# The last bank by halves of the tokens, and value products of two rounds together

### What is the reference?

```python
x = x + 0.5 * (1 + gate0) * swiglu(adaln(x), w_ffn1_in, w_ffn1_out)
h = adaln(x)
q, k, v, xc, gate_b, gate_c = split(h @ w_in)
y_attn = chunked_rel_attention(rms(q), rms(k), v, rel_bias)  # 8 heads; own chunk of 64 and the 8 before it
y_conv = gate_b * causal_depthwise_conv(gate_c * xc, w_conv, b_conv)
x = x + (1 + gate1) * (concat(rms(y_attn), rms(y_conv)) @ w_out)
x = x + 0.5 * (1 + gate2) * swiglu(adaln(x), w_ffn2_in, w_ffn2_out)
x = rms_norm(x, g_final)   # over the width, token by token
```

### What was edited?

In loop 2 of the mixer (`mx == 1`) the value products of rounds r-2 and r-1 are both issued in round r when r is even, behind that round's transposes and score products; odd rounds issue none, and the products of rounds 14 and 15 follow the loop. After the mixer's second half the steps that feed the next norm's input (`first_u`, `first_lo`, `first_hi`) of tiles 2 and 3 stand behind later updates of x. GpSimd's low splits of output weights (`out_lo`) wait for VectorE's convolution steps (`y_tmp`). At the end the last of the four banks is computed as two halves of 256 tokens in two banks, the first half's products ahead of the second's; update of x, square, sums, power, spread, final products and stores go by half, and stores take two tiles at a time. The stores' lines on the two issuing queues are left out of the diff.

```diff
@@ -1113,11 +1135,14 @@
                     power(NORM_CONV[mx])
                     y_sum(0)
                     conv_lo(0)
+                    pool.wait_ge(y_tmp, KA * mx + 2)
                     out_lo(0)
                     conv_lo(1)
+                    pool.wait_ge(y_tmp, KA * mx + 3)
                     out_lo(1)
                     y_sum(1)
                     conv_lo(2)
+                    pool.wait_ge(y_tmp, KA * mx + 4)
                     out_lo(2)
                     conv_lo(3)
                     out_lo(3)
...
@@ -1133,11 +1158,17 @@
             power(7)
             groups(1)
             power(8)
-            power(9)
-            pool.wait_ge(rstd_done, rstd_count(9))
-            for i, k in enumerate(FINAL_POOL):
-                pool.wait_ge(xg_done, i + 1)
-                nc.gpsimd.tensor_tensor(col(out_sb1, k * T, T), xt(1, k), col(rstd, T, T), ALU.mult).then_inc(out_rest, 1)
+            pool.wait_ge(bc_done, 9)
+            for e in range(HALVES):
+                pool.wait_ge(var_done, 10 + e)
+                nc.gpsimd.tensor_tensor(rinv[:, 2 * e:2 * e + 2], var[:, 2 * e:2 * e + 2], mhalf[:, 2 * e:2 * e + 2],
+                                        ALU.pow).then_inc(pow_done, 1)
+            pool.wait_ge(xg_done, len(FINAL_POOL))
+            for e in range(HALVES):
+                pool.wait_ge(rstd_done, rstd_count(9) + e)
+                for k in FINAL_POOL:
+                    nc.gpsimd.tensor_tensor(half_of(out_sb1, k, e), half_of(x, KD + k, e), half_of(rstd, 1, e),
+                                            ALU.mult).then_inc(out_rest, 1)
 
 
         @block.scalar
...
-                act.dma_start(out[KD + k], col(out_sb1, k * T, T)).then_inc(out_stored, 16)
+            def store_end(e, k, n, done, count):
+
+                act.wait_ge(done, count)
+                dst = out[bass.ds(KD + k, n), :, e * H:(e + 1) * H].rearrange("a p c -> p a c")
+                src = col(out_sb1, k * T, n * T).rearrange("p (a c) -> p a c", a=n)[:, :, e * H:(e + 1) * H]
+                act.dma_start(dst, src).then_inc(out_stored, 16)
+
+            def square_end(e):
+
+                act.wait_ge(xu_done, 28 * HALVES + e)
+                if e == 0:
+                    act.wait_ge(acc_done, end_acc())
+                nc.scalar.activation(half_of(sq, 0, e), half_of(x, KD + KH - 1, e), ACT.Square).then_inc(sq_done, 1)
+
+            def spread_end(e):
+
+                act.wait_ge(bc_done, 11 + 2 * e)
+                nc.scalar.copy(half_of(rstd, 1, e), bank[FINAL_COPY[e]][:, e * H:(e + 1) * H]).then_inc(rstd_done, 1)
 
             def first_part(m):
 
@@ -1420,6 +1464,10 @@
                 for e in range(KH):
                     if F == 0 and e < 2:
                         mix_hi(MX[0] + e)
+                    if F == 1 and e == KH - 1:
+                        square_end(0)
+                        square_end(1)
+                        continue
                     act.wait_ge(xu_done, 28 * F + 24 + e + 1)
                     square(xt(1, e), n1, KH + e)
                 if F == 0:
...
@@ -1770,10 +1818,12 @@
                     else:
                         for i in ((1, 2), (3,))[m] if m < 2 else ():
                             mix_hi(b + MIX_CHUNKS[mx] + KH + i)
-                        if m < KH:
+                        if m < 2:
                             first_hi(KH + m)
                         if m % 2:
                             in_hi(1, 0, m // 2)
+                        if m in (4, 5):
+                            first_hi(KH + m - 2)
                     act.wait_ge(x_done, CREDIT + KD * mx + m + 1)
                     square(xt(mx, m), NORM_OF_MIX[mx], m)
                     act.dma_start(xs[mx, :, m * T:(m + 1) * T], xt(mx, m)).then_inc(xs_out, 16)
@@ -1795,14 +1845,13 @@
                 t2_hi(1, k)
             groups(1)
             down(1)
-            act.wait_ge(bc_done, 11)
-            nc.scalar.copy(col(rstd, T, T), bank[SPREAD_BANK][:]).then_inc(rstd_done, 1)
-            store(KD)
-            store(KD + 2)
-            store_rest(0)
-            store(KD + 4)
-            store_rest(1)
-            act.wait_ge(out_stored, 16 * HALVES * KD)
+            spread_end(0)
+            store_end(0, 2, 2, out_done, KD + 4)
+            spread_end(1)
+            store_end(0, 6, 2, out_rest, 2)
+            store_end(1, 2, 2, out_done, KD + len(FINAL_DVE) + 4)
+            store_end(1, 4, 2, out_done, KD + 2 * len(FINAL_DVE))
+            act.wait_ge(out_stored, OUT_STORES)
 
 
         @block.vector
...
@@ -2264,10 +2313,9 @@
                     mix_lo(MX[0] + 2)
                     mix_lo(MX[0] + 3)
                 else:
-                    for e in range(KH):
+                    for e in range(KH - 1):
                         x_update(1, s, e)
-                        if e < KH - 1:
-                            add_square(n1, KH + e)
+                        add_square(n1, KH + e)
 
             dve.wait_ge(small_in, 16)
             nc.vector.tensor_scalar(qg[:], sm[:, SM_QG:SM_QG + 1], HD ** -0.5, None, ALU.mult)
@@ -2816,12 +2864,16 @@
                     else:
                         for i in ((1, 2), (3,))[m] if m < 2 else ():
                             mix_lo(b + MIX_CHUNKS[mx] + KH + i)
-                        if m < KH:
+                        if m < 2:
                             first_u(1, KH + m)
                             first_lo(1, KH + m)
                         x_out(m)
+                        if m in (3, 4):
+                            first_u(1, KH + m - 1)
                         if m % 2:
                             in_lo(1, 0, m // 2)
+                        if m in (3, 4):
+                            first_lo(1, KH + m - 1)
 
             mean(7)
             dve.wait_ge(xs_out, 16 * HALVES * KD)
@@ -2836,13 +2888,45 @@
             sums_t34(1, 0, KH)
             first_hid1(1)
             groups(1)
+            def x_end(e):
+
+                if e == 0:
+                    dve.wait_ge(fo_done, 3 * STEPS * HALVES + 1)
+                else:
+                    dve.wait_ge(w_used, FO[1] + OC * STEPS)
+                d = half_of(x, KD + KH - 1, e)
+                b = bank[END_BANK[e]][:, e * H:(e + 1) * H]
+                nc.vector.scalar_tensor_tensor(d, b, gate(2, KH - 1), d, ALU.mult, ALU.add).then_inc(xu_done, 1)
+
+            def mean_end(e):
+
+                dve.wait_ge(stat_mm, 10 + e)
+                if e == 0:
+                    dve.wait_ge(pow_done, 9)
+                nc.vector.tensor_scalar(var[:, 2 * e:2 * e + 2], bank[FINAL_BANK[e]][:, 0:2], 1.0 / D, EPS,
+                                        ALU.mult, ALU.add).then_inc(var_done, 1)
+
+            def final_end(e, i):
+
+                if i == 0:
+                    dve.wait_ge(bc_done, 10 + 2 * e)
+                k = FINAL_DVE[i]
+                nc.vector.scalar_tensor_tensor(half_of(out_sb1, k, e), half_of(x, KD + k, e),
+                                               sm[:, SM_GF + k:SM_GF + k + 1],
+                                               bank[FINAL_BANK[e]][:, e * H:(e + 1) * H],
+                                               ALU.mult, ALU.mult).then_inc(out_done, 1)
+
             down(1)
-            mean(9)
-            dve.wait_ge(bc_done, 10)
-            for k in range(KD):
-                if k not in FINAL_POOL:
-                    nc.vector.scalar_tensor_tensor(col(out_sb1, k * T, T), xt(1, k), sm[:, SM_GF + k:SM_GF + k + 1],
-                                                   bank[STAT_BANK[9]][:], ALU.mult, ALU.mult).then_inc(out_done, 1)
+            x_end(0)
+            mean_end(0)
+            x_end(1)
+            for i in range(EARLY_FINALS):
+                final_end(0, i)
+            mean_end(1)
+            for i in range(EARLY_FINALS, len(FINAL_DVE)):
+                final_end(0, i)
+            for i in range(len(FINAL_DVE)):
+                final_end(1, i)
 
 
         @block.tensor
@@ -2882,17 +2966,41 @@
                                           start=True, stop=True)
                 mm.then_inc(stat_mm, 1)
 
-            def last_stats(n):
-
-                pe.wait_ge(acc_done, norm_acc(n) + NORM_TILES[n])
-                for t in range(TT):
-                    nc.tensor.matmul(bank[STAT_BANK[n]][:, t:t + 1], acc[:, t * P:(t + 1) * P], one2[:, 0:1],
+            def end_stats(e):
+
+                dst = bank[FINAL_BANK[e]]
+                pe.wait_ge(acc_done, end_acc())
+                for t in range(2):
+                    a = (2 * e + t) * P
+                    nc.tensor.matmul(dst[:, t:t + 1], acc[:, a:a + P], one2[:, 0:1],
                                      start=t == 0, stop=False, skip_group_check=True)
-                pe.wait_ge(sq_done, norm_sq(n) + NORM_TILES[n])
-                for t in range(TT):
-                    mm = nc.tensor.matmul(bank[STAT_BANK[n]][:, t:t + 1], sq[:, t * P:(t + 1) * P], one2[:, 0:1],
```

(99 more changed lines are left out.)

### Where does the old version spend its time?

How to read it: one execution, slowest core, us unless ns; L and a number is a source line. 1 busy time by engine, 2 the same in 40 slices (tenths; PEclk the granted TensorE clock), 3 DMA queues, 4 the chain that set the end, 5 groups by cost and what they waited for, 6 DMA issues and landing times.

```text
span 1774.5 us, 21883 instructions
## 1 busy us (share of the span) xinstructions
PE 1743.6 (98%) x8580; PEld 1433.9 (81%) x8580; DVE 1172.7 (66%) x1358; ACT 696.9 (39%) x899; POOL 504.2 (28%) x284
## 2 busy tenths in 40 slices
PE   6999999999999999999999999999999999999997
PEld 5888888888888888886788878888888888888886
DVE  7988776666786674647865685685444445477656
ACT  4443232333443443326444384443333333434342
POOL 1045555664100000304410241334454334210000
PEclk9999999999999999999999999999999999999999
DMA  9046655556867225431344312313233333575633
GB/s 357 30 146 224 213 188 172 171 195 224 324 234 254 83 90 190 165 120 37 103 141 147 117 51 69 112 58 120 89 92 98 104 108 131 205 281 207 223 92 113
DMA packets 86965, 269.66 MB, mean 152 GB/s; under 512 B 8288, under 2 KB 8416, under 8 KB 85344
## 3 DMA queue, kind: packets, MB, share of 16 engines
q1 hardware_dynamic: 82704, 260.94, 43.6%
q10 hardware_dynamic: 4176, 7.60, 1.1%
HBM read 215.55 MB, written 52.95 MB: 151 GB/s over the span
## 4 chain that ended last, share of the span: by engine, by line
PE 86%; issue 6%; DVE 4%; DMA 1%; ACT 1%; POOL 1%; DVEq 0%; SPq 0%; ACTq 0%; POOLq 0%
PE quad L2858 12%; PE quad L2859 12%; PE quad L2860 12%; PE pair L2858 10%; PE pair L2859 10%; PE pair L2860 10%; PE quad L2852 3%; PE quad L2854 3%; PE quad L2853 3%; PE pair L2852 2%; PE pair L2853 2%; PE pair L2854 2%; PE quad L3269 1%; PE pair L3313 1%; DMA raw<-w_mix 1%
## 5 line engine op out<-in xcount | busy, mean ns | idle before, releaser
L2858 PE MATMUL quad<-cb,w_hi 128*128 128x512 f32 x528 | 205.5, 389 | 0.6 <-DVE w_lo L1820 0.6
L2859 PE MATMUL quad<-cb,w_hi 128*128 128x512 f32 x528 | 205.4, 389 | 0.0
L2860 PE MATMUL quad<-cb,w_lo 128*128 128x512 f32 x528 | 205.4, 389 | 0.0
L2858 PE MATMUL pair<-h_hi,w_hi 128*128 128x512 f32 x428 | 167.1, 390 | 0.7 <-DVE x L2736 0.7
L2860 PE MATMUL pair<-h_hi,w_lo 128*128 128x512 f32 x428 | 166.6, 389 | 0.0
L2859 PE MATMUL pair<-h_lo,w_hi 128*128 128x512 f32 x428 | 166.5, 389 | 0.0
L2858 PE MATMUL quad<-h_hi,w_hi 128*128 128x512 f32 x396 | 155.0, 392 | 2.1 <-DVE h_lo L1957 2.1
L2859 PE MATMUL quad<-h_lo,w_hi 128*128 128x512 f32 x396 | 154.8, 391 | 0.0
L2860 PE MATMUL quad<-h_hi,w_lo 128*128 128x512 f32 x396 | 154.7, 391 | 0.0
L946 POOL TENSOR_TENSOR rinv<-var,mhalf 128x4 f32<-128x4 f32 x10 | 13.8, 1377 | 484.9 <-DVE var L1860 484.9
L1830 DVE TENSOR_TENSOR w_lo<-a,w_hi 128x1024 fp32r<-128x1024 f32 x84 | 97.3, 1158 | 81.3 <-ACT w_hi L1205 81.2
(11 more groups left out here) (362 smaller groups left out, 4111.4 us busy)
## 6 DMA issues: line engine op xcount, KB each, us to landing
raw<-hs SPq DMA_DIRECT2D x70, 512.0 KB, 3.7
ada_w<-w_ada SPq DMA_DIRECT2D x56, 512.0 KB, 4.2
raw<-w_mix SPq DMA_DIRECT2D x46, 512.0 KB, 3.7
hs<-tt SPq DMA_DIRECT2D x20, 1024.0 KB, 6.5
a<-w_f1o SPq DMA_DIRECT2D x30, 512.0 KB, 6.5
a<-w_f2o SPq DMA_DIRECT2D x30, 512.0 KB, 5.7
ga<-w_f1i SPq DMA_DIRECT2D x22, 512.0 KB, 4.4
ua<-w_f1i SPq DMA_DIRECT2D x22, 512.0 KB, 4.5
```

What stands on the lines that cost most here:

```text
L2858: nc.tensor.matmul(dst, lh, rh, start=first, stop=False, skip_group_check=True)
L2859: nc.tensor.matmul(dst, lh, rl, start=False, stop=False, skip_group_check=True)
L2860: return nc.tensor.matmul(dst, ll, rh, start=False, stop=False, skip_group_check=True)
```

### What were the times without the change?

| what | before |
|---|---|
| time, median of 3 runs | 1776.32 us (1775.92 to 1776.57) |
| the profiled execution, its own time | 1776.31 us |
| span of its trace | 1774.5 us |
| TensorE (PE) busy | 1743.6 us, 98% |
| VectorE (DVE), ScalarE (ACT), GpSimd (POOL) busy | 66%, 39%, 28% |
| PE busy in loop 2, 1025 to 1050 us and 1050 to 1070 us | 23.93 of 25 us, 18.76 of 20 us |
| DVE and ACT busy from 1025 to 1050 us | 20.76 us, 20.10 us |
| PE waits for score steps (`nmax`), whole run | 2.8 us in 7 waits |
| PE waits for the last updates of x after the mixer | 0.7 us |
| transposes of one round (1053.20 to 1053.96 us) | 0.76 us |

### What happened to the run time?

Change in run time: +0.77%.

The changed kernel takes 1789.99 us (median of 4 runs, 1789.09 to 1790.6) against 1776.12 us before: 13.9 us longer, a ratio of 1.0077 with a 95% interval from 1.0064 to 1.0089. The span of its trace is 1788.8 us, 14.3 us more than before, and the mean granted clock 0.996.

A forecast was written before the change was run, and what follows sets the result against it. The prediction took TensorE to bound the kernel. From 1776.3 us it added 11 for loop 2 and took off 2.5 for the end and 0.5 for x updates and splits: 1784 us, range 1774 to 1791.

The forecast's parts named there:

- TensorE is the bound and VectorE runs in step with it: Kernel and loop 2: TensorE bounds both; in loop 2 VectorE keeps step, needing 1.5 us score steps and 1.0 us copies.
- The cycle of score steps, score products, value products, copies, score steps, copies, 8.0 us for two rounds: Loop 2: copies wait for value products behind score products; 7.6 us plus hand-offs gives 8.0; six pairs of rounds add 8 us.
- the 6.7 of the prediction: Loop 2 before the change: two rounds of TensorE's transposes, score products and value products take 6.7 us.
- Row and convolution steps, 3 us: Loop 2, even rounds: seven VectorE steps of 0.7 us each, hidden before, now partly add, say 3 us.
- Loop 2, 11 us: Loop 2 of the mixer: becomes 11 us longer, from the two-round cycle (8 us) and row and convolution steps (3 us).
- The end, 2.5 us: Kernel's end: first half's update, statistics and part of its final products run under second half's products; 2.5 us shorter.
- Splits (GpSimd's low parts of the output weights) and order of x updates together, 0.5 us at most: Order of x updates and splits: saves 0.5 us at most, since TensorE waits 0.7 us there.
- The strongest way to the other side: Loop 2: score steps in hand shorten copies' wait, loop unchanged, end gives 4 us: 1772 us; faster by over 0.2% had 0.15.

### Why was the prediction right, and where its terms were not?

The prediction was slower, 1784 us with a range of 1774 to 1791; measured were 1789.99 us, near the range's upper end: 13.9 us more than before, where 8 were forecast.

The main cause: issuing the value products of two rounds in every second round costs 18.8 us. With the old order of the value products and all else changed the kernel took 4.9 us less than before, where the changed kernel took 13.9 us more. The copies' wait for late value products, with the low clock that followed, is 12.8 us of it; three parts can be told apart.

- **The overwritten buffer, about 9 us.** Copies of round r write the buffer that the value products of round r-2 read. Once those stood behind round r's score products, VectorE waited 24.1 us for them in seven rounds, where it had waited for none before. With value products that read other data, so that no copy had to wait, 12.8 of the 18.8 us went; that takes the low clock away as well, which is the second part, and 12.8 - 3.8 is left for this one.
- **The low clock, about 4 us.** TensorE's waits were followed by three stretches of about 3 us at a granted clock of 0.50 (1.2 GHz); forty value products took 3.42 us in one of them and 2.40 at full clock. Thirty unused transposes put into the waits kept the clock at 1.00, and the kernel became 3.8 us faster for more work; three stretches of the loop became 1.5 us shorter each.
- **What stays without the copies' wait, about 6 us.** With value products that read other data the kernel still lost 6.0 us to the old order; TensorE's waits for score steps, copies and the last row step were 7.6 us there against 2.0. The loss stands in the three pairs of rounds with a row step (1.1 to 1.7 us each) and in the loop's first and last rounds. Pairs of rounds without a row step lost nothing (6.61 us against 6.67), so rounds of uneven length are not dear by themselves. The row step, which multiplies the result of the value products, waited 1.4 to 1.7 us for them in each of the three, and the odd round's copies stood behind it, with no value products on TensorE to run meanwhile. This is read from the trace; no run took that wait away alone.

The prediction's steps, one by one:

- **TensorE is the bound and VectorE runs in step with it: right.** Products and copies had their old durations at full clock; only waits and the clock were added.
- **The cycle of score steps, score products, value products, copies, score steps, copies, 8.0 us for two rounds: right in kind and, where little else happens, in size.** Two cycles with one convolution step, those from rounds 6 and 10, are 8.7 us, the 8.0 and the step of 0.7; with the old order they take 6.67, the 6.7 of the prediction. From round 2 to 4 the cycle doesn't show: the 8.2 us there are TensorE's own work, with 1.7 us for a norm's sums and their spread, and were 7.9 before. Moving the value products ahead of the score products gave back only 3.6 us: the cycle then closes through the score steps, which wait for the score products behind forty value products. So, as far as this run shows, the exact place within the even round matters less than that all products of two rounds stand in it.
- **Row and convolution steps, 3 us: too small.** The other three cycles, those with a row step, take 10.6 to 11.5 us; two of them hold a stretch of low clock, and with unused transposes that kept the clock up the three take 10.8, 10.1 and 9.1. Above the 8.0 us of each cycle, and with the two convolution steps of 0.7, that is 7.4 us. In the first, from round 4 to 6 at full clock, the excess of 2.8 us is 2.0 on VectorE, between the score steps and the odd round's copies (0.7 of waiting for ScalarE, then the row and the convolution step), and 0.8 on TensorE, where a wait and the spread of the reciprocal sums stand between score products and value products. The spread and the wait for ScalarE were in no term.
- **The clock: left out.** That waits of 1 to 2 us would be followed by half the clock was no term of the sum, and it was 3.8 us.
- **Loop 2, 11 us: the mis-sized term.** It became 17.1 us longer; 19.2 us if counted from the loop of 60.37 us that the rest of the change gives. Of the 17.1, 3.1 lie outside rounds 2 to 14, where the sum had nothing: most of it is TensorE's waits of 0.7 us before round 2 and 1.2 us behind the last round, and the third stretch of low clock.
- **The end, 2.5 us: right in size, and in kind for the first half's update and sums.** The trace shows 2.0 us from the update of x by the last bank but one: counted from there the last half's update comes 1.15 us later than the whole bank's did, and from it to the last final product are 3.1 us less. The prediction had a part of the first half's final products run under the second half's products; none did. They begin at 1779.26 us, behind the last update, and run while the second half's sums are formed and spread. With the order of x updates the gain was 2.3 us, measured with the old order of the value products and the splits free.
- **Splits (GpSimd's low parts of the output weights) and order of x updates together, 0.5 us at most: wrong for the splits.** The prediction looked at TensorE's wait of 0.7 us behind the mixer. The gain lay elsewhere: two convolution steps of VectorE in loop 2 took 1.85 us before, beside a split on GpSimd, and 0.70 us when the split waits for them. With the old order of value products, letting the splits wait took the kernel from 2.3 to 4.9 us under the time before, and loop 2 from 62.51 to 60.37 us.

By measurements the 13.9 us divide into 18.8 - 2.7 - 2.3. That they add up proves nothing, since all three are differences between the same runs; only the end's 2.3 has a second source, the 2.0 of the trace. That the total lay nearer the prediction than the loop did is luck: the unforeseen gain of the splits stood against the unforeseen clock.

The strongest way to the other side, that score steps in hand would absorb the copies' wait, did not come true: VectorE makes its steps in order, and behind a copy that may not start (2.76 us in round 6) stand the score steps that TensorE needs next.

### What carries over to other kernels?

Before products are gathered into every second round, ask which buffer they read and who writes it next: with two buffers the writer waits for the reader, and the reader's lateness passes to all that stands behind the writer on its engine. Ask too which step reads the result of the products: it comes later as well, and so does all that stands behind it. A round that loses its products has nothing to run during such waits; where none arose, uneven rounds cost nothing here. When a change adds waits of a microsecond or two to an engine that was busy throughout, look at the granted clock of the stretch as well as at the waits.

### What did the runs show of the hardware?

TensorE's granted clock fell to 0.50 (1.2 of 2.4 GHz) in loop 2 although no wait of the loop was longer than 2.1 us; ahead of the first fall it was busy 2.70 of 4.5 us. It did not fall after every wait: the two longest, 2.13 us before 1044.83 us and 2.14 us before 1065.06 us, were followed by full clock, and the three falls came with waits of 1.1 to 1.2 us. Ahead of 1044.83 us TensorE was busy 2.09 of 4.8 us, less than ahead of the first fall. Which waits bring a fall stays open; that they bring it is shown by the kernel with unused transposes in five of them, whose clock stayed at 1.00.

A step of VectorE that reads two operands from SBUF (`yc` and `rstd`, 128x512) took 1.85 us when it was issued 1.06 us after a subtraction of 2.36 us began on GpSimd (1044.70 us in the trace before), and 0.70 us where the split was held back until it was done. It ended at 1047.61 us, 0.55 us after GpSimd's, as if it had only begun then. The two rows:

```profile
1044.70 2.36 POOL L1043 TENSOR_TENSOR w_lo<-raw,w_hi 128x1024 fp32r<-128x1024 f32 x1
1045.76 1.85 DVE L2633 SCALAR_TENSOR_TENSOR qsq<-yc,sm,rstd 128x512 f32<-128x512 f32 x1
```

The Trainium skill, SBUF — State Buffer, section "SBUF: two separate sides", says that a VectorE operation with two SBUF inputs and a GpSimd operation that reads SBUF take a shared pair of ports exclusively, and the later one blocks until the first is done. The trace agrees: 1.85 against 0.70 us.
